# GpSimd's low halves of split weights in pieces of 512 columns

## The edit

Every 128x2048 subtraction of GpSimd becomes four of 128x512, each counted on GpSimd's own semaphore; after the last of a group GpSimd waits for that count and raises the semaphore that TensorE waits on. The single-row pieces of the first group, and with them the ones that VectorE makes, stay as they were.

```diff
+        pool_rows = [3]
+
         def split_lo(eng, w, i, done):
 
             k, n = piece(w, i)
             hi, lo = halves(w)
             eng.wait_ge(hi_ready, n)
-            eng.tensor_tensor(lo[:, k, :], raw(w)[:, k, :], hi[:, k, :], ALU.subtract).then_inc(done, 1)
+            if k.stop - k.start == 1:
+                eng.tensor_tensor(lo[:, k, :], raw(w)[:, k, :], hi[:, k, :], ALU.subtract).then_inc(done, 1)
+                return
+            for row in range(k.start, k.stop):
+                eng.tensor_tensor(lo[:, row, :], raw(w)[:, row, :], hi[:, row, :], ALU.subtract).then_inc(pchain, 1)
+                pool_rows[0] += 1
+            eng.wait_ge(pchain, pool_rows[0])
+            eng.sem_inc(done, 1)
...
             pool.wait_ge(hi_ready, W_HI + 1)
-            pool.tensor_tensor(mix_lo[:, 4:8, :], mixT[:, 4:8, :], mix_hi[:, 4:8, :], ALU.subtract).then_inc(lo_ready, 1)
+            for c in range(RC):
+                pool.tensor_tensor(mix_lo[:, 4 + c, :], mixT[:, 4 + c, :], mix_hi[:, 4 + c, :], ALU.subtract).then_inc(pchain, 1)
+                pool_rows[0] += 1
+            pool.wait_ge(pchain, pool_rows[0])
+            pool.sem_inc(lo_ready, 1)
             for i in range(WO_PIECES):
                 k = wo_piece(i)
                 pool.wait_ge(hi_ready, W_HI + 2 + i)
-                pool.tensor_tensor(wo_lo[:, k, :], wo_sb[:, k, :], wo_hi[:, k, :], ALU.subtract).then_inc(lo_ready, 1)
+                for row in range(k.start, k.stop):
+                    for n in range(2):
+                        cols = slice(512 * n, 512 * (n + 1))
+                        pool.tensor_tensor(wo_lo[:, row, cols], wo_sb[:, row, cols], wo_hi[:, row, cols], ALU.subtract).then_inc(pchain, 1)
+                        pool_rows[0] += 1
+                pool.wait_ge(pchain, pool_rows[0])
+                pool.sem_inc(lo_ready, 1)
```

## What the kernel has to compute

```python
h = rms_norm(x, g_pre_mix[l]) * (1 + scale1) + shift1
proj = h @ w_in[l]
q, k, v, qi, ki, wi, xr, xg = jnp.split(proj, IN_OFFSETS, axis=-1)
...
y_attn = sparse_indexed_attention(q, k, v, qi, ki, wi)
y_rnn = rglru_branch(xr, ...) * jax.nn.gelu(xg)
mix = jnp.concatenate([y_attn, y_rnn], axis=-1) @ w_out[l]
x = x + gate1 * rms_norm(mix, g_post_mix[l])
...
y = hierarchical_moe(h2, ...)
```

## Where the time went without the edit

| | before |
|---|---|
| time, median of 3 runs | 706.33 us (701.96 to 708.25) |
| span of the profiled execution | 697.9 us |
| TensorE (PE) busy | 550.4 us, 79% of the span |
| VectorE (DVE) busy | 330.3 us, 47% |
| ScalarE (ACT) busy | 183.2 us, 26% |
| GpSimd (POOL) busy | 175.7 us, 25%, in 174 instructions |
| GpSimd's low halves of input weights, 128x2048 | 10 instructions, 46.0 us |
| the same of the first group, 128x512 | 4 instructions, 8.7 us |
| GpSimd's low halves of output weights, 128x2048 | 4 instructions, 18.2 us |
| GpSimd's low half of the mix, 128x2048 | 1 instruction, 4.5 us |

### One profiled run, no edit

The page is one execution under the profiler, slowest core; times in us unless marked ns, Lnnn a source line. Parts: engine busy times, 40 slices in busy tenths (PEclk is TensorE's granted clock), DMA queues, the critical chain, the costliest instruction groups (busy, mean ns, idle before and its releaser), DMA issues.

```text
span 697.9 us, 9060 instructions
## 1 busy us (share of the span) xinstructions
PE 550.4 (79%) x3223; PEld 358.8 (51%) x3223; DVE 330.3 (47%) x778; ACT 183.2 (26%) x341; POOL 175.7 (25%) x174
## 2 busy tenths in 40 slices
PE   1669999999998964599995595977879997887800
PEld 1348854576754722368784363544546554555400
DVE  3397366479997679862677211111112221112227
ACT  4051143222144556342323020100111111111132
POOL 1062222052250025400000452222214333222105
PEclk9969999999999989589996598999989999999955
DMA  8990303146731098330118399999999999999262
GB/s 362 386 323 16 120 1 119 62 174 248 289 134 60 1 388 347 110 123 9 50 41 337 85 315 376 392 395 381 384 397 408 391 367 378 405 383 410 117 249 120
DMA packets 40706, 168.48 MB, mean 241 GB/s; under 512 B 11796, under 2 KB 11828, under 8 KB 25312
## 3 DMA queue, kind: packets, MB, share of 16 engines
q1 hardware_dynamic: 35120, 159.56, 60.4%
q0 software_dynamic: 5408, 8.48, 3.7%
q10 hardware_dynamic: 144, 0.00, 0.0%
HBM read 163.73 MB, written 12.67 MB: 253 GB/s over the span
## 4 chain that ended last, share of the span: by engine, by line
PE 46%; DMA 24%; DVE 21%; issue 4%; ACT 3%; SPq 1%; POOLq 0%; DVEq 0%; POOL 0%; ACTq 0%
DMA region_w<-in_w_up_dram 19%; PE ps L1076 11%; PE ps L1095 5%; PE ps L1010 4%; PE ps L847 4%; DMA region_w<-in_w_ada_dram 4%; PE ps L883 3%; PE ps L837 3%; DVE region_m L1515 3%; PE ps L841 3%; DVE small L1512 3%; PE ps L820 3%; PE ps L1065 2%; DVE region_t L1644 1%; DVE region_t L1619 1%
## 5 line engine op out<-in xcount | busy, mean ns | idle before, releaser
L1076 PE MATMUL ps<-region_w,region_y 128*64 128x256 f32 x960 | 122.9, 414 | 39.4 <-DMA region_w<-in_w_up_dram 37.9
L1076 PEld LDWEIGHTS ps<-region_w,region_y 128*64 128x64 f32 x960 | 80.4, 150 | 91.8 <-issue 67.7
L427 POOL TENSOR_TENSOR split_w<-region_w,split_w 128x2048 fp32r<-128x2048 f32 (+1 forms) x14 | 54.7, 3915 | 149.6 <-ACT split_w L420 149.6
L1769 DVE COPY region_qk<-ps 128x128 f32<-128x128 f32 x32 | 9.3, 291 | 149.0 <-PE ps L1084 149.0
L706 POOL DMA_INDIRECT y_dram<-region_y,small x32 | 32.4, 1014 | 161.8 <-DVE region_y L1775 161.8
L1350 ACT ACTIVATE region_y<-ps 64x256 f32<-64x256 f32 x32 | 12.1, 378 | 195.9 <-PE ps L1076 195.9
L1095 PE MATMUL ps<-region_w,region_qk 128*64 128x512 f32 x240 | 58.1, 605 | 1.1 <-issue 1.1
L1775 DVE COPY region_y<-ps 128x512 f32<-128x512 f32 x32 | 22.1, 691 | 64.2 <-PE ps L1095 64.2
L837 PE MATMUL ps<-split_w 128*128 128x512 f32 x128 | 35.2, 419 | 5.5 <-ACT split_w L1187 5.5
L847 PE MATMUL ps<-split_w 128*128 128x512 f32 x128 | 37.0, 418 | 2.6 <-DVE split_w L427 2.6
L694 POOL DMA_INDIRECT region_t<-h_dram,small x32 | 31.6, 988 | 28.0 <-POOL small L691 28.0
(11 more groups left out here) (245 smaller groups left out, 897.9 us busy)
## 6 DMA issues: line engine op xcount, KB each, us to landing
region_w<-in_w_gate_dram SPq DMA_DIRECT2D x30, 1024.0 KB, 13.6
region_w<-in_w_up_dram SPq DMA_DIRECT2D x30, 1024.0 KB, 18.5
region_w<-in_w_down_dram SPq DMA_DIRECT2D x30, 1024.0 KB, 21.0
region_w<-in_w_ada_dram SPq DMA_DIRECT2D x16, 1024.0 KB, 4.7
region_w<-in_w_in_dram SPq DMA_DIRECT2D x6, 2048.0 KB, 10.1
region_w<-in_w_ada_dram SPq DMA_DIRECT2D x4, 2048.0 KB, 17.6
region_h<-in_w_out_dram SPq DMA_DIRECT2D x1, 4096.0 KB, 14.6
region_h<-y_dram SPq DMA_DIRECT2D x8, 512.0 KB, 7.1
```

Of the source, the lines that this page charges most:

```text
L427: eng.tensor_tensor(lo[:, k, :], raw(w)[:, k, :], hi[:, k, :], ALU.subtract).then_inc(done, 1)
L1076: last = pe.matmul(ps[2 + j % 2][CAP * m:CAP * m + CAP, 0:FE], xgT[:, j % 2, k, :], (w_g, w_u)[m][:, k * FE:(k + 1) * FE], start=(k == 0), ...
```

## Expected

It took VectorE, blocked by GpSimd's long subtractions, to bound the kernel where the change acts; about 6.5 us back in the attention plus under 1 us in the recurrent stage gave 700 us, range 695 to 705.

## Timing with the edit

Change in run time: -1.4%.

| | before | after |
|---|---|---|
| time, median of 4 runs | 704.14 us (700.22 to 708.25) | 694.29 us (693.40 to 695.13) |
| ratio | | 0.9856, 95% interval 0.9814 to 0.9897 |
| span of the profiled execution | 697.9 us | 692.3 us |
| VectorE busy | 330.3 us | 319.6 us |
| GpSimd busy | 175.7 us in 174 instructions | 189.1 us in 219 |

The account below looks back on a forecast made before the run.

Parts of the forecast that it names:

- What bounds the kernel: Attention: VectorE, not GpSimd, bounds; its scalings cannot pass GpSimd's long subtractions, 4.56 us each, 13.67 us for three.
- What was lost before: Attention, old kernel: a two-column scaling and two pairs of 128x384 scalings lose 15.6 us to GpSimd's subtractions.
- What stays lost: Attention, 512-column pieces: each softmax pair still loses 2.6 us over three blocked operations, some 9 us in all.
- The step that failed: Attention: 15.6 us lost before, some 9 us still lost after, so about 6.5 us given back.
- The smaller terms: Recurrent stage: under 1 us gained, as runs of blocked operations alternate with the pieces.
- The few hundred nanoseconds: Output weights' groups: extra time per group costs nothing, since the output projection needs the low halves only at about 308 us.
- way to the other side: Five earlier groups: dear handing over, 2.18 us a piece, adds some 2 us each; about 714 us; slower by over 1% 0.09.

## Review

### Why the prediction was right in its cause and short in its sum

**What bounds the kernel.** The prediction said that VectorE, not GpSimd, bounds the attention, since its scalings of on-chip data can't get past GpSimd's long subtractions. That was right, and it is the main cause of the gain: the attention gave 8.65 us. With the output weights' subtractions in pieces of 2048, 1024, 512 and 256 columns and all else as in the new kernel, the attention took 55.3, 48.7, 47.6 and 42.8 us, and 40.2 us with no such subtraction (one profile each); with the output weights' pieces as the only change it was 47.4 us against 56.3 us before. The pairs of 128x384 scalings that met the subtractions took 9.12, 2.73, 2.66 and 1.2 to 1.6 us in these kernels, and 0.75 us with GpSimd out of the way. The whole time of the kernel with the output weights' pieces alone, 698.62 against 704.62 us by the medians, doesn't show the gain by itself (ratio 0.9961, interval 0.9910 to 1.0012); the stage does.

Scalings from on-chip memory, and products of two on-chip operands, are delayed until the subtraction ends (a two-column scaling took 3.09 us instead of 0.17 us, a 128x512 product in the recurrence of the kernel before 3.57 us, its neighbour 0.68 us), while a masked maximum that reads the matmul banks and on-chip memory took 0.55 us in the middle of a GpSimd group, as elsewhere. The Trainium skill, page "SBUF — State Buffer", section "SBUF: two separate sides", says that GpSimd and VectorE share a pair of ports as an exclusive lock, held for the whole instruction, against VectorE's two-port modes and operations with two on-chip inputs; the trace agrees, with 0.75 us against 9.14 us for the same two scalings.

**What was lost before.** The prediction put VectorE's loss in that stretch at 15.6 us. The kernel without the output weights' subtraction bears it out: the same operations took 0.17 and 0.75 us there.

**What stays lost.** The prediction reckoned that with pieces of 512 columns each pair of softmax scalings, with the two-column scaling ahead of it, would still lose 2.6 us, and 9 us in all. In the kernel after the operations blocked by the output weights' pieces took 13.9 us (1.08 + 2.66 + 1.18 + 2.66 + 1.04 + 2.66 + 2.66) against 3 x 0.17 + 4 x 0.75 = 3.5 us unblocked, so 10.4 us stayed lost, and VectorE's blocked time gave back 5.2 us, not 6.5 us.

**The step that failed** is the sum that gave the attention's gain: 15.6 us of blocked time before, less 9 us after, "gives back about 6.5 us". It took VectorE's blocked time for the whole gain of the attention and put VectorE's own waits for TensorE at nothing. The attention gained 8.65 us. VectorE's busy time fell by 5.05 us, and the time in which VectorE was not busy fell by another 3.60 us: its waits for the attention's matmuls went from 6.6 to 3.0 us. Before, a stall of 12 us in one piece let ScalarE and TensorE finish what they had and stop. TensorE stood 10.82 us and later 3.29 us, came back at the lower of its two clock levels (granted 0.50, 1.2 GHz), and VectorE waited 3.55 us in four waits for its matmuls after the two stalls. After the change TensorE stood 2.5 us at most for these results and also fell to the lower level in places, but the next pair's blocked scalings mostly covered that: with the output weights' pieces alone it ran at 0.50 for 8 us, and VectorE waited 0.9 us in the whole stage for the score matmuls, against 3.5 us before.

**The smaller terms.** The prediction gave the recurrence under 1 us, since runs of blocked operations alternate with the pieces. Measured: 0.86 us against one profile of the kernel before, 2.49 us against another in which TensorE ran eight gate matmuls in 3.30 us instead of 1.93 us, so that part belongs to that execution. The index scores, not named in the prediction, gained 0.6 us.

**The rest.** The few hundred nanoseconds that the pieces add to a group (5.03 us for four against 4.61 us for one beside the top-k rounds) cost nothing, as the prediction said: TensorE asked for the output weights' low halves at the end of the attention. The expert stage moved with the attention and kept its length, 308.6 us against 308.7 and 307.3 us in two profiles of the kernel before. The prediction's way to the other side, that handing over is dear and each 512-column piece costs 2.18 us, didn't come about; a piece in the attention took 1.27 us. (By its own terms, five groups at some 2 us on 706.33 us, that way leads to about 716 us and not 714 us.)

**The time.** 694.29 us lies 0.7 us under the range of 695 to 705 us and 5.7 us under the forecast of 700 us. Of these 5.7 us 2.2 us are in the starting point: the forecast went out from 706.33 us for the kernel before, and with a fourth run its median is 704.14 us. The forecast was a gain of 6.3 us, and the medians say 9.85 us. By stages the gain from the sixth unit of the input projection to the first gather is 10.06 us against one profile of the kernel before and 11.71 us against another; to the end of the execution it is 8.77 and 11.80 us. The spans of 697.9 and 692.3 us differ by only 5.6 us because the kernel before had reached the sixth unit at 82.85 us there and the kernel after at 89.05 us. In the eight profiles of this case, with the same code up to that unit but for the groups of the second set of weights, the sixth unit began between 82.85 and 93.29 us, twice under 87 us, both times in the kernel before. In the six profiles of changed kernels TensorE waited 5.5 to 7.4 us for GpSimd's low halves of the first group, in the two of the kernel before it didn't. No edit lies ahead of that wait, and the kernel with the output weights' pieces alone, unedited up to the attention, has it too (6.9 us). From the median span of 19 runs of the kernel before, 702.7 us, and the 612 to 615 us that follow the sixth unit in its profiles, an estimate for an ordinary start of it is 88 to 91 us, like the others; so the start is more likely chance than an effect of the change, but no run settles it.

### What to carry to other kernels

Where GpSimd and VectorE both work on on-chip memory, a blocked operation of VectorE waited here for as long as one GpSimd instruction at most (two scalings took 9.14 us beside instructions of 4.56 us); cut GpSimd's background work into pieces that are short against the chain that VectorE serves, even if GpSimd gets slower by it. To size the gain, count not only the blocked operations but also the idle time that follows a long stall, when the other engines have run dry and TensorE may come back at its lower clock. Where the piece sizes form groups, look at how VectorE's operations fall against them: half the size did not halve the loss here, from 1024 to 512 columns it changed the attention by 1.1 us and from 512 to 256 by 4.9 us.

### What the runs showed of the hardware that was not expected

- The taking of turns is not always even. In the start of the input projection of the new kernel two GpSimd subtractions of 128x512 took 10.06 us, while VectorE did four of its own in 2.48 us undisturbed, and TensorE then waited 5.5 us for GpSimd's; in the first profile of the kernel before the two engines alternated, 8.73 us for four on GpSimd and 6.97 us for four on VectorE. In the kernel with the output weights in pieces of 1024 columns, the same up to there, GpSimd's four took 14.67 us. It looks as if an engine whose instructions follow one another without a gap can keep the other out; no run tried it by itself.
- VectorE's smallest operations are held up like large ones: a scaling of 128x2 took 3.09 us instead of 0.17 us, as long as what was left of GpSimd's instruction.
- TensorE's mean granted clock in the attention rose from 0.79 to 0.86 with the change and was 0.96 with 256 columns. The mean is not what shortened the stage: with the output weights' pieces alone it was 0.82 and the attention 47.4 us, with all the other pieces and not these 0.83 and 55.3 us. What counts is whether TensorE is at the lower level while another engine waits for it: a run of four 64x512 matmuls of 2.08 us instead of 1.30 us accounts for 0.8 of the 1.0 us by which the attentions of 56.3 and 55.3 us differ.
